# Hybrid encoder trunk, end of the last attention layer and expert routing: token halves, counted logits and GpSimd tables

## The edit

The last four blocks of the last projection are done for token half 0 and then for token half 1, so that residual, squares and transposes of half 0 can run beside the matmuls of half 1. The router product has the router's weights as its stationary operand, padded to 32 columns, on four column tiles of the array, and yields logits by expert (partial sums of four tiles), which two small matmuls with `collect` add up and turn to tokens by experts. Item 0 (expert 0) is chosen by counting, for each token, the logits above that of expert 0; its positions and `sel` come before the choice of two experts is made. Positions and counts of all experts follow after the gather. All tables are computed by GpSimd, in 84 instructions that each wait for the one before, where VectorE did them in some 50; `tables_ready` is waited for in every big item before its gates are copied, at `x == 14`. The tables' tiles move behind a gap, and `before_rt` is only that gap.

```diff
-        X_BANKS = [(0, 1, 2, 3), (4, 6, 5, 7), (0, 2, 1, 3), (0, 2, 1, 3)]
+        X_BANKS = [(0, 1, 2, 3), (4, 6, 5, 7), (0, 2, 1, 3), (6, 7, 0, 1)]
+        LG_BANKS = (5, 3)
            ...
@@ -533,9 +536,98 @@
                                     base=0, pattern=[[-1, P]], channel_multiplier=1).then_inc(suffix_ready, 1)
             for k in range(2, 4):
                 norm(k)
-            for r, value in enumerate(ORDER):
+            for r, value in enumerate(ORDER[0:FIRST_OVF]):
                 last = nc.gpsimd.memset(order[:, r:r + 1], float(value))
-            last.then_inc(order_ready, 1)
+            step(last)
+
+            G = nc.gpsimd
+
+            def compare(o, a, b, op):
+
+                step(G.tensor_tensor(o, a, b, ALU.subtract))
+                step(G.tensor_scalar(o, o, 0.0, None, op))
+
+            def sum8(o, v):
+
+                step(G.tensor_tensor(v(0, 4), v(0, 4), v(4, 8), ALU.add))
+                step(G.tensor_tensor(v(0, 2), v(0, 2), v(2, 4), ALU.add))
+                return G.tensor_tensor(o, v(0, 1), v(1, 2), ALU.add)
+
+            def rows8(a):
+                return a.unsqueeze(1).to_broadcast([P, N_EXP, N_EXP])
+
+            def of_rows(a, n):
+                return a.unsqueeze(1).to_broadcast([P, n, N_EXP])
+
+            pool.wait_ge(counted, 2)
+            step(G.tensor_scalar(key[:, :], cnt[:, :], float(N_EXP), None, ALU.mult))
+            step(G.tensor_tensor(key[:, :], key[:, :], iota[:, 0:N_EXP], ALU.add))
+            step(G.memset(key[:, 0:1], -1.0))
+            compare(less[:, :, :], rows8(key[:, :]), key[:, :].unsqueeze(2).to_broadcast([P, N_EXP, N_EXP]), ALU.is_lt)
+            step(sum8(place[:, :].unsqueeze(2), lambda a, b: less[:, :, a:b]))
+            step(G.tensor_scalar(cap2[:, :], place[:, :], 0.5, None, ALU.is_gt))
+            step(G.tensor_scalar(wide[:, :], place[:, :], NS + 0.5, None, ALU.is_gt))
+            step(G.tensor_tensor(wide[:, :], wide[:, :], cap2[:, :], ALU.subtract))
+            step(G.tensor_scalar(wide[:, :], wide[:, :], 1.0, None, ALU.add))
+            step(G.tensor_scalar(cap[:, :], wide[:, :], -float(P - SMALL), -float(SMALL), ALU.mult, ALU.add))
+            step(G.tensor_tensor(ovf[:, :], cnt[:, :], cap[:, :], ALU.add))
+            step(G.tensor_scalar(ovf[:, :], ovf[:, :], 0.0, None, ALU.is_gt))
+            step(G.tensor_tensor(wide[:, :], wide[:, :], ovf[:, :], ALU.mult))
+            step(G.tensor_tensor(cap2[:, :], ovf[:, :], wide[:, :], ALU.subtract))
+
+            def running(o, v, t):
+
+                step(G.tensor_copy(t[:, 0:1], v[:, 0:1]))
+                step(G.tensor_tensor(t[:, 1:8], v[:, 1:8], v[:, 0:7], ALU.add))
+                step(G.tensor_copy(o[:, 0:2], t[:, 0:2]))
+                step(G.tensor_tensor(o[:, 2:8], t[:, 2:8], t[:, 0:6], ALU.add))
+                step(G.tensor_copy(t[:, 0:8], o[:, 0:8]))
+                step(G.tensor_tensor(o[:, 4:8], t[:, 4:8], t[:, 0:4], ALU.add))
+
+            running(csum, wide, key)
+            running(csum2, cap2, key)
+            n_wide, n_narrow = csum[:, N_EXP - 1:N_EXP], csum2[:, N_EXP - 1:N_EXP]
+            step(G.tensor_scalar(extra[:, 0:1], n_wide, 1.0, None, ALU.min))
+            step(G.tensor_scalar(extra[:, 1:2], n_narrow, 0.5, None, ALU.is_gt))
+            step(G.tensor_scalar(extra[:, 2:3], n_narrow, 2.5, None, ALU.is_gt))
+            step(G.tensor_tensor(extra[:, 1:2], extra[:, 1:2], extra[:, 2:3], ALU.add))
+            step(G.tensor_scalar(extra[:, 1:2], extra[:, 1:2], n_wide, None, ALU.max))
+            step(G.tensor_scalar(cap2[:, :], csum2[:, :], extra[:, 0:1], None, ALU.mult))
+            step(G.tensor_tensor(cap2[:, :], cap2[:, :], csum2[:, :], ALU.add))
+            step(G.tensor_tensor(extra[:, 2:3], n_narrow, extra[:, 0:1], ALU.mult))
+            step(G.tensor_scalar(extra[:, 2:3], extra[:, 2:3], extra[:, 1:2], None, ALU.max))
+            step(G.tensor_scalar(csum[:, :], csum[:, :], 2.0, -1.0, ALU.mult, ALU.add))
+            step(G.tensor_tensor(csum[:, :], csum[:, :], cap2[:, :], ALU.subtract))
+            step(G.tensor_tensor(csum[:, :], csum[:, :], wide[:, :], ALU.mult))
+            step(G.tensor_tensor(csum[:, :], csum[:, :], cap2[:, :], ALU.add))
+            compare(oh[:, 0:FIRST_OVF, :], of_rows(place[:, :], FIRST_OVF),
+                    order[:, 0:FIRST_OVF].unsqueeze(2).to_broadcast([P, FIRST_OVF, N_EXP]), ALU.is_equal)
+            compare(oh[:, FIRST_OVF:, :], of_rows(csum[:, :], OVF),
+                    iota[:, 1:1 + OVF].unsqueeze(2).to_broadcast([P, OVF, N_EXP]), ALU.is_equal)
+            step(G.tensor_tensor(oh[:, FIRST_OVF:, :], oh[:, FIRST_OVF:, :], of_rows(ovf[:, :], OVF), ALU.mult))
+            step(G.tensor_tensor(prod[:, :, :], oh[:, :, :], of_rows(iota[:, 0:N_EXP], ITEMS), ALU.mult))
+            step(sum8(tf[:, :].unsqueeze(2), lambda a, b: prod[:, :, a:b]))
+            G.tensor_copy(item_expert[:, :], tf[:, :]).then_inc(items_ready, 1)
+            G.tensor_scalar(final_i[:, :], extra[:, 2:3], float(PAIRS - 1), None, ALU.add).then_inc(items_ready, 1)
+
+            step(G.tensor_tensor(posc[:, :, :], posn[:, :, :], cap[:, :].unsqueeze(1).to_broadcast([P, TC, N_EXP]), ALU.add))
+            for c in range(TC):
+                step(G.tensor_tensor(prod[:, 0:FIRST_OVF, :], oh[:, 0:FIRST_OVF, :], of_rows(posn[:, c, :], FIRST_OVF), ALU.mult))
+                step(G.tensor_tensor(prod[:, FIRST_OVF:, :], oh[:, FIRST_OVF:, :], of_rows(posc[:, c, :], OVF), ALU.mult))
+                step(sum8(pm_tab[:, :, 0, c].unsqueeze(2), lambda a, b: prod[:, :, a:b]))
+                step(G.tensor_tensor(prod[:, :, :], oh[:, :, :], of_rows(msk[:, c, :], ITEMS), ALU.mult))
+                step(sum8(pm_tab[:, :, 1, c].unsqueeze(2), lambda a, b: prod[:, :, a:b]))
+            pool.wait_ge(counted, 3)
+            step(G.tensor_tensor(m2[:, :], den[:, :], m1[:, :], ALU.mult))
+            step(G.tensor_tensor(oh1[:, :, :], oh1[:, :, :], m1[:, :].unsqueeze(2).to_broadcast([P, TC, N_EXP]), ALU.mult))
+            step(G.tensor_tensor(oh2[:, :, :], oh2[:, :, :], m2[:, :].unsqueeze(2).to_broadcast([P, TC, N_EXP]), ALU.mult))
+            step(G.tensor_tensor(gates[:, :, :], oh1[:, :, :], oh2[:, :, :], ALU.add))
+            for c in range(TC):
+                step(G.tensor_tensor(prod[:, :, :], oh[:, :, :], of_rows(gates[:, c, :], ITEMS), ALU.mult))
+                last = sum8(g_tab[:, :, c].unsqueeze(2), lambda a, b: prod[:, :, a:b])
+                if c < TC - 1:
+                    step(last)
+            last.then_inc(tables_ready, 1)
            ...
+            for m in range(4, 6):
                 split_high(H_SBO + RING + m)
-
-
-            for b in range(3):
+            act.wait_ge(h_ready[3], 2)
+            squares(3, 0, xm[:, 0, :])
+            split_high(H_SBO + RING + 6)
+
+            for b in range(4):
                 act.wait_ge(x_tr[3], b + 1)
-                copy(xr[:, 2 * b:2 * b + 2, :], ps[:, X_BANKS[3][b], :].rearrange("p (a s) -> p a s", a=2)).then_inc(xhi_ready[3], 1)
-            squares(3, 0, xm[:, 0, :])
+                copy(xr[:, b % 2 * 4:b % 2 * 4 + 4, b // 2 * P:b // 2 * P + P],
+                     ps[:, X_BANKS[3][b], :].rearrange("p (k s) -> p k s", k=4)).then_inc(xhi_ready[3], 1)
+            for c in range(TC):
+                act.wait_ge(lg_done, c + 1)
+                copy(lgT[:, c * P:(c + 1) * P], ps[:, LG_BANKS[c], 0:P]).then_inc(xhi_ready[3], 1)
             act.wait_ge(rstd_ready[3], 1)
-            act.wait_ge(ss_ready[3], 2)
-            copy(xm[:, 1, :], h[:, 1, :], scale=rstd[:, 3, 1:2]).then_inc(xm_ready, 1)
+            copy(xm[:, 0, :], h[:, 0, :], scale=rstd[:, 3, 0:1]).then_inc(xm_ready, 1)
+            split_high(H_SBO + RING + 7)
+
+            gathered_high(0, 0)
             act.wait_ge(gap_ready, 1)
             nc.scalar.activation(den[:, :], best[:, :], ACT.Exp).then_inc(gap_exp, 1)
            ...
@@ -1241,6 +1338,7 @@
                     if x in HIDDEN_AT:
                         low(HIDDEN_AT.index(x))
                     if x == 14:
+                        dve.wait_ge(tables_ready, 1)
                         item_gates(g)
                         choose(g + 1, following)
            ...
             heads_low(1)
 
             step(V.tensor_scalar(rank[:, :], iota[:, 0:N_EXP], -1.0, float(N_EXP), ALU.mult, ALU.add))
-            for m in range(4, 7):
+            step(V.memset(router_w[:, :, :], 0.0))
+            V.tensor_tensor(router_w[:, :, 0:N_EXP], router[:, :, :],
+                            gcol[:, G_FFN1:G_FFN1 + KD].unsqueeze(2).to_broadcast([P, KD, N_EXP]), ALU.mult)
+            V.tensor_reduce(collect[:, :], ident[:, :].rearrange("p (j m) -> p m j", m=32)[:, 0:N_EXP, :], AX, ALU.add).then_inc(router_ready, 1)
+
+            def residual_half(c):
+                for n in range(2):
+                    hv = h[:, c, n * 512:(n + 1) * 512]
```

(195 more changed lines are left out.)

## The computation

```python
# h is the residual stream, 256 tokens x 1024. DEPTH = 2: layer 0 is latent attention and a dense
# SwiGLU; layer 1 is stick-breaking attention and a mixture of 8 experts, 2 for each token.
h = h + stick_breaking(rms_norm(h, attn_norms[layer]), *sb_params[0], k_sh, v_sh)   # ends in o @ w_o
f_in = rms_norm(h, ffn_norms[layer])
h = h + moe(f_in, *moe_params[0])
return rms_norm(h, final_norm)

def moe(h, router, w_gate_up, w_down):
    xt = h.reshape(B * S, D)
    probs = jax.nn.softmax((xt @ router).astype(jnp.float32), axis=-1)
    top_p, top_i = lax.top_k(probs, TOP_K)                       # 2 of 8
    top_p = top_p / jnp.sum(top_p, axis=-1, keepdims=True)
    gates = jnp.sum(jax.nn.one_hot(top_i, N_EXPERTS) * top_p[..., None], axis=1)
    y = jnp.zeros_like(xt)
    for e in range(N_EXPERTS):
        y = y + gates[:, e:e + 1] * swiglu(xt, w_gate_up[e], w_down[e])   # 1024 -> 2 x 2816 -> 1024
    return y.reshape(B, S, D)
```

## Baseline

| | |
|---|---|
| median of 3 runs | 1127.97 us (1125.87 to 1128.82) |
| profiled execution | 1129.17 us, span 1127.3 us |
| TensorE matmul (PE) busy | 1084.9 us, 96% of the span |
| VectorE (DVE) busy | 626.4 us, 56% |
| ScalarE (ACT) busy | 522.6 us, 46% |
| GpSimd (POOL) busy | 23.5 us, 2%, 94 instructions |
| DMA, 560 to 800 us | 408 GB/s, busy share 1.02 |
| DMA, 500 to 560 us | 322 GB/s, PE busy 60.00 of 60 us |
| DMA, 422 to 435.4 us | 0 GB/s |
| granted TensorE clock, 422 to 427 us | 0.54; from 427 us on 1.00 |

### Profiler output for the unedited kernel

How to read it: one execution, slowest core, us unless ns; L and a number is a source line. 1 busy time by engine, 2 the same in 40 slices (tenths; PEclk the granted TensorE clock), 3 DMA queues, 4 the chain that set the end, 5 groups by cost and what they waited for, 6 DMA issues and landing times.

```text
span 1127.3 us, 15880 instructions
## 1 busy us (share of the span) xinstructions
PE 1084.9 (96%) x5832; PEld 812.4 (72%) x5832; DVE 626.4 (56%) x712; ACT 522.6 (46%) x577; POOL 23.5 (2%) x94
## 2 busy tenths in 40 slices
PE   9998999999999999999998999998999998999994
PEld 9887888888898788888354888355888455888451
DVE  6866455455654448896106896106897105897102
ACT  6555444344435643775004775005775004776001
POOL 1100000000000000000000000000000000000000
PEclk9999999999999999999999999999999999999998
DMA  9933566555454332998999999999999999999994
GB/s 347 361 115 113 187 187 187 187 187 187 153 184 149 123 102 83 381 363 320 329 415 409 404 416 409 389 414 410 404 415 410 399 413 411 404 414 409 393 413 191
DMA packets 110935, 343.47 MB, mean 305 GB/s; under 512 B 11613, under 2 KB 38282, under 8 KB 100618
## 3 DMA queue, kind: packets, MB, share of 16 engines
q1 hardware_dynamic: 110714, 341.93, 80.0%
q10 hardware_dynamic: 144, 0.52, 0.1%
HBM read 341.37 MB, written 1.05 MB: 304 GB/s over the span
## 4 chain that ended last, share of the span: by engine, by line
PE 80%; DMA 7%; DVE 7%; SPq 2%; ACT 1%; issue 1%; POOL 0%; POOLq 0%; ACTq 0%; DVEq 0%
PE ps L1491 20%; PE ps L1486 19%; PE ps L1488 19%; PE ps L1487 19%; DMA raw<-moe_w_gate_up_dram 5%; DMA raw<-moe_w_down_dram 2%; SPq L372 2%; DVE wlo L966 1%; PE ps L1831 1%; DVE wlo L953 1%; DVE wlo L955 1%; ACT whi L565 1%; DVE h L1220 1%; DVE h L1148 1%; DMA raw<-mla_w_down_dram 1%
## 5 line engine op out<-in xcount | busy, mean ns | idle before, releaser
L565 ACT ACTIVATE whi<-raw 128x2048 fp32r<-128x2048 f32 (+2 forms) x203 | 341.7, 1688 | 241.3 <-PE ps L1488 222.8
L966 DVE TENSOR_TENSOR wlo<-raw,whi 128x2048 fp32r<-128x2048 f32 x151 | 345.5, 2293 | 115.7 <-ACT whi L565 114.4
L1486 PE MATMUL ps<-whi,xhi 128*128 128x512 f32 (+3 forms) x688 | 264.1, 384 | 12.5 <-DVE wlo L966 9.7
L1488 PE MATMUL ps<-wlo,xhi 128*128 128x512 f32 (+3 forms) x688 | 260.2, 378 | 0.0
L1487 PE MATMUL ps<-whi,xlo 128*128 128x512 f32 (+3 forms) x688 | 259.6, 377 | 0.0
L1486 PEld LDWEIGHTS ps<-whi,xhi 128*128 128x128 f32 x688 | 129.9, 189 | 40.0 <-DVE wlo L966 8.9
L1491 PE MATMUL ps<-raw,xs 128*64 128x512 f32 (+2 forms) x1024 | 155.0, 461 | 0.0
L1488 PEld LDWEIGHTS ps<-wlo,xhi 128*128 128x128 f32 x688 | 129.5, 188 | 24.0
L1487 PEld LDWEIGHTS ps<-whi,xlo 128*128 128x128 f32 x688 | 129.9, 189 | 22.5
L1491 PEld LDWEIGHTS ps<-raw,xs 128*64 128x64 f32 x1024 | 68.3, 137 | 81.7 <-issue 71.5
L1486 PE MATMUL ps<-whi,hhi 128*128 128x512 f32 x264 | 106.0, 401 | 0.0
(11 more groups left out here) (299 smaller groups left out, 1005.4 us busy)
## 6 DMA issues: line engine op xcount, KB each, us to landing
raw<-moe_w_gate_up_dram SPq DMA_DIRECT2D x256, 512.0 KB, 13.9
raw<-moe_w_down_dram SPq DMA_DIRECT2D x80, 1024.0 KB, 17.9
raw<-moe_w_gate_up_dram SPq DMA_DIRECT2D x96, 384.0 KB, 9.3
raw<-ffn_w_gate_up_dram SPq DMA_DIRECT2D x44, 512.0 KB, 4.9
raw<-ffn_w_down_dram SPq DMA_DIRECT2D x22, 512.0 KB, 4.2
raw<-kv_shared_w_dram SPq DMA_DIRECT2D x16, 512.0 KB, 4.1
raw<-moe_w_gate_up_dram SPq DMA_DIRECT2D x32, 256.0 KB, 9.6
raw<-moe_w_down_dram SPq DMA_DIRECT2D x16, 512.0 KB, 18.4
```

The source lines that it names most:

```text
L565: return nc.scalar.activation(o, i, ACT.Copy, scale=scale)
L966: V.tensor_tensor(wlo[:, s, :].rearrange("p a w -> p (a w)"), raw[:, (hh // 2) % RAW, :], whi[:, s, :].bitcast(F32).rearrange("p a w -> p ...
L1486: pe.matmul(o, a_hi, b_hi, start=start, stop=False, skip_group_check=True)
L1488: return pe.matmul(o, a_hi, b_lo, start=False, stop=stop, skip_group_check=True)
```

## Expected

A chain through TensorE, ScalarE and VectorE, then a full TensorE through the first big item, was taken to set the end. 1128 - 10 + 15 = 1133 us; predicted 1132 us, 1117 to 1142 us.

## Measured

The kernel now needs 0.66% more time.

The changed kernel takes 1135.07 us (median of 4 runs, 1133.32 to 1135.25) against 1127.81 us (median of 4, 1125.87 to 1128.82) before: a ratio of 1.0066, 95% interval [1.0049, 1.0084]. It is slower by about 7 us. Its profiled execution took 1133.32 us, with a span of 1131.4 us against 1127.3 us.

The account below looks back on a forecast made before the run.

Parts of the forecast that it names:

- GpSimd would stand still while VectorE splits weights: In item 0, 84 serial GpSimd instructions, about 30 us undisturbed, stop during VectorE's splits, which fill 2.29 of every 2.72 us.
- the first matmul of the first expert about 8 us earlier: Chain from the last projection's last matmul at 413.2 us to item 0's first at 435.4 us: about 8 us shorter.
- a gap of 1.75 us that would close: At 448.8 us TensorE idles 1.75 us because VectorE works on tables between two splits; this is added to the gain.
- the residual and the transposes: Between last projection and item 0: half of the residual and the transposes leaves the chain, about 2 us.
- in the logits: Between last projection and item 0: part of the logits leaves the chain, about 1.5 us.
- the choice of experts and the clock keeping: Choice of two experts and overlong clock keeping before the positions leave the chain ahead of item 0, about 3.5 us.
- from the gather on: VectorE's tables ahead of the low parts leave the chain before item 0's first matmul, about 1.5 us.
- two rows: GpSimd's selT product, begun at 605.51 us beside a split, took 2.00 us and ended 0.47 us after the split.
- about two pass for each split: In item 0, with gaps of 0.43 us between splits, about two GpSimd instructions pass for each split.
- about 39 done near 472 us: Counts arrive near 431 us; VectorE reaches the wait near 472 us, after 14 splits, with about 39 GpSimd instructions done.
- 45 left: At the wait in item 0, 45 mostly wide instructions take about 16 us with VectorE idle; TensorE loses about 15 us.
- VectorE's lead over TensorE: At the wait for the tables in item 0, VectorE leads TensorE by about 1 us.

## Looking back

### Why the prediction was right: what was gained early was given back at the wait for the tables

**The main cause.** The change moved the routing tables onto GpSimd as 84 instructions in a row and lets VectorE wait for them in the first big item. The expectation was that GpSimd would stand still while VectorE splits weights and come too late. It did: VectorE waited 15.66 us, TensorE idled 15.43 us, and the kernel took 1135.07 us instead of 1127.81 us. With the tables back on VectorE and all else of the change kept, the kernel took 1126.71 us, beside 1126.33 us for the kernel before in the same series. The forecast was 1132 us, from a sum of 1133 us, between 1117 and 1142 us; the kernel lost 7.3 us where the forecast had 4 to 5.

**The gain ahead of it.** The prediction put the first matmul of the first expert about 8 us earlier and added a gap of 1.75 us that would close, 10 us in all. The trace has 10.44 us (435.40 to 424.96 us, 0.6 of which lay ahead of the end of the last projection already) and the gap closed: 12.2 us. The gain was undersized by 2 us. From the last matmul of the projection to the first of the expert it is 9.8 us: 1.5 us in the residual and the transposes (2 forecast), 2.4 us in the logits (1.5), 4.2 us from there to the gather, where the choice of experts and the clock keeping stood (3.5), and 1.7 us from the gather on (1.5). The logits and the choice were undersized. Of the other 0.6 us 0.4 are no more than what two executions of the kernel before differ by at that place. The first matmuls of these stages (transposes, router, clock keeping behind the logits, gather), before and then in the changed kernel:

```profile
414.96 2.29 PE L1506 MATMUL ps<-ident,h 128*128 128x128 f32 x16 [0.27 <-DVE h L1148]
417.08 0.96 PE L1491 MATMUL ps<-router,xr 128*128 128x8 f32 x8
422.13 5.07 PE L1491 MATMUL ps<-ident 128*128 128x128 f32 x24
429.21 3.81 PE L1491 MATMUL ps<-sel,xm 128*128 128x128 f32 x32
```

```profile
412.81 2.21 PE L2050 MATMUL ps<-ident,h 128*128 128x128 f32 x16
414.94 0.64 PE L1543 MATMUL ps<-xr,rt_router_w 128*32 128x128 f32 x16
417.64 1.14 PE L1543 MATMUL ps<-ident 128*128 128x128 f32 x8
420.50 3.81 PE L1543 MATMUL ps<-sel,xm 128*128 128x128 f32 x32 [0.23 <-DVE sel L1492]
```

The medians do not confirm it in full: with the tables on VectorE about 3 us of it should have been left, and the ratio to the kernel before was 1.0000 [0.9989, 1.0011].

**How GpSimd is held up.** The prediction took from two rows that a GpSimd instruction beside a split ends just behind the split, and that about two pass for each split of 2.29 us in a period of 2.72 us. The trace of the changed kernel shows that pattern: a small instruction took 2.1 to 2.35 us beside a split and 0.2 to 0.3 us in the gaps. It is a matter of VectorE's running instruction and not of GpSimd's own speed: with VectorE waiting ahead of the splits the 84 took 27.1 us instead of 55.5, none over 0.42 us. It is held until the running instruction ends: with each split made by two instructions of 1024 elements the held ones took 0.96 to 1.36 us (but one 2.21), 50 instead of 39 were done within 0.2 us of VectorE's coming to the wait, and the wait fell to 11.68 us (1131.38 us, a ratio of 1.0037). VectorE's gate product at 448.95 us, which has one input in PSUM and one in SBUF, held nobody up: instructions of GpSimd of 0.19 and 0.20 us ran at 449.15 and 449.42 us. The Trainium skill, SBUF — State Buffer, "Who interferes with whom", says that a VectorE instruction with two SBUF inputs contends with a GpSimd instruction that reads SBUF, and that what they contend for is an exclusive lock. These rows agree, for the split reads `raw` and `whi`, both in SBUF.

**What was left at the wait.** Predicted: about 39 done near 472 us, 45 left, some 16 us for them, 15 us lost on TensorE. Measured: 39 done at 469.2 us, 45 left, 15.5 us to 484.7 us, 15.43 us idle. The 39 agree in part by luck: two for each of 14 splits are 28, and the forecast did not say where the others come from. In the trace 24 passed beside the splits and in their gaps, 4 ahead of the first split, and 11 around VectorE's products with an input from PSUM, which it did not name. The start and the end of the stretch also came 2 and 3 us earlier than forecast. VectorE's lead over TensorE, put at about 1 us, was 3.8 us at the wait, but 3.5 us of VectorE's work stood behind the wait and ahead of TensorE's next matmul, so 0.2 us of it counted. With the wait moved nine units later, 61 were done, VectorE waited 7.81 us and the kernel took 1127.02 us, a ratio of 1.0002 to the kernel before.

**What the sum lacked.** After 15 us without matmuls the granted clock was 0.50, and for about 4 us the matmuls came every 0.43 us instead of 0.23: 2 us more. The prediction had no term for it. The Trainium skill, TensorE: Matmul & The Clock Gate, "Part 1: The HAM clock gate", names 1.2 GHz as the state of an idle engine; the trace agrees, with 0.50 at 486 to 492 us. The 2 us lost to the clock and the undersized gain nearly cancel, so the trace's own sum at the end of the first big item, 4.96 us slower, is that of the prediction (15 less 10) by luck in part.

**What stays open.** The medians differ by 7.3 us where the traces differ by 5.0 at the end of the first big item and by 4.1 in the span. In the runs of the changed kernel and of its four variants the median lies 2.3 to 3.4 us higher against the kernel before than the traces say at the end of the first big item. That the spans differ by less than the medians comes from which executions were profiled: 1133.32 us, the shortest of the changed kernel's four, and 1129.17 us, longer than all four of the kernel before. Those two differ by 4.15 us, as the spans do. The kernel before by itself scattered from 1124.1 to 1131.1 us. Where an execution gains or loses these 2 to 3 us no trace shows, for two traces of the kernel before agree within 0.4 us up to the end of the first big item and within 0.1 us behind it; so whether the change has a small cost beyond the wait was not settled.

### What to carry to other kernels

Before moving small work to GpSimd, look at what VectorE does beside it: if VectorE streams long instructions with both inputs in SBUF, count GpSimd's instructions, not their elements, and expect about two of them to pass in each period of VectorE (here 84 of them took 55 us instead of 27, even with VectorE idle for the last 15 us). A wait for such work should stand as late as its first reader allows: nine units later was worth about 7 us. A gain ahead of a stage stays a gain only if everything that the stage waits for comes earlier with it.

### What the runs showed of the hardware

A GpSimd instruction that was held up did not queue for long. It went as soon as the one running VectorE instruction ended, even where VectorE had the next ready, with one exception: beside halved splits one took 2.21 us and outlasted two of them. In the changed kernel a split beside it took 2.32 us at most, against 2.29. So GpSimd slowed the splits hardly at all, while they doubled its time.

It also goes the other way round. VectorE's copy of two gates, which takes 0.16 us in all eight items of the kernel before, took 0.56 us at 484.75 us in the changed kernel and ended with the product of 256 elements that GpSimd had begun at 484.68 us. With the wait nine units later a split that began 0.06 us behind a GpSimd product of 112 elements took 2.52 us. In these rows VectorE started second and was held up in its turn; the tables cost it little, as nearly all of them took under 0.4 us alone.

The router product on four column tiles of 32 was cheaper than I had counted: 16 matmul instructions of 128 columns took 0.64 us (at 414.94 us), where 16 transposes of 128 columns by the full array took 2.21 us in the same trace: 0.04 us for one against 0.14 us. The 32 instructions of the router product are 1.3 us of matmuls now. From the first of them to the logits by token, with two pieces of clock keeping and the product with `collect`, it is 2.9 us, against the 5 us from 417.1 to 422.1 us before, with two pieces of clock keeping as well.
